# Both layers' set-up of the state-space tables re-ordered in a 2-layer hybrid decoder on eight cores

## The diff under test

- **Order.** Layer 0 is set up first and layer 1 beside unit 0. DVE: powers(0), the norm's two squares, B of layer 0 up to bbr and bbi, the eight `scale`, then the big products of layer 0, ssm steps of unit 0, then the powers and products of layer 1, with `y_skip(0)` ahead of the last complex product, then `setup_end` and the first `pool`. The other three `pool` go into the tail at m = 1, 3, 5.
- **PE.** Layer 0's transposes stand inside head(0) behind its fourth group, its spreading matmuls (into `pm`) between the bin pieces; layer 1's transposes and taps stand behind the out pieces, and its 8 spreading matmuls inside tail(0) by the table SPREAD. ACT's Toep copies follow them.
- **bf16 from DVE.** BTr, BTi and Cout are written in bf16 by the instruction that combines the products; ACT's casts go. The transposes are bf16 matmuls with a bf16 identity.
- **Tables through DRAM.** Both layers' tables are stored. Layer 0's are in SBUF for unit 0, are overwritten by layer 1's, and are loaded back ahead of unit 1; layer 1's are loaded in unit 2 as before. Stores of layer 0 are spread over SP's program.
- **SP and POOL.** X of unit 0 is loaded ahead of layer 1's constants; the copies of old state (o_psh, o_csh) move behind the tables; `load_x(1)` moves behind shuffle_y(0). POOL waits for X of unit 0 before it loads weights; the first GLU tiles no longer wait, as the temporaries moved (into X1, h2 and a_ff).

```diff
+SPREAD = [(0, 1), (2,), (3, 4), (5,), (6,), (7,), (), ()]
 # SP
+        store_e(0)
         shuffle_u(0)
-        e.wait_ge(s_set, 2)
-        load_x(1)
+        store_bc(0)
+        store_toep(0, s_ts[0])
         shuffle_y(0)
+        store_e(1)
+        store_bc(1)
+        e.wait_ge(s_set, 1)
+        load_x(1)
+        e.wait_ge(s_ts[1], 80)
+        load_tables(0, s_t0)
+        store_toep(1, s_tst)
+        e.wait_ge(s_tst, 16)
+        load_toep(0, s_t0t)
 # POOL
+        for q in range(4):
+            e.wait_ge(s_x[0][q], 32)
 # PE, head
+                if v == 0 and c == 4:
+                    turn_b(0)
 # PE, tail, behind z1
+                if v == 0:
+                    for k in SPREAD[m]:
+                        spread(1, k)
 # PE, program
-        setup(1)
         stats("n1", 0)
         head(0, -1)
-        setup(0)
+        taps(0)
         for i in range(4):
+            spread(0, 2 * i)
+            spread(0, 2 * i + 1)
             bin_piece(0, i)
         for i in range(4):
             out_piece(0, i)
+        turn_b(1)
+        taps(1)
         tail(0)
 # PE, spread of layer 1: half a PSUM tensor, free once ACT copied Toep k - 2
+                side(k % 2, s_tp, 8 + k + 1)
+                out = pside[:, k % 2, :]
 # ACT, tail, behind the three tanh
+                if v == 0 and m > 0:
+                    for i in SPREAD[m - 1]:
+                        toep_out(1, i)
 # DVE, tail, ahead of merge
+                if v == 0 and m in (1, 3, 5):
+                    pool(0, (m + 1) // 2)
 # DVE, program
-        setup(1)
+        setup_powers(0)
+        square("n1", 0, 6)
+        square("n1", 0, 7)
+        setup_b(0)
...
+        setup_powers(1)
+        setup_b(1)
+        for ri in range(2):
+            setup_bt(1, ri)
+        setup_cout(1, 0)
         y_skip(0)
+        setup_cout(1, 1)
+        setup_end()
+        pool(0, 0)
         tail(0)
```

More of the change, by code:

```diff
@@ L352, in build_program @@
     s_stc = sem("stcs_landed")
-    s_tst = sem("tables_stored")
+    s_ts = [sem("tables%d_stored" % l) for l in range(L)]
+    s_tst = sem("Toep1_stored")
+    s_t0 = sem("tables0_landed")
+    s_t0t = sem("Toep0_landed")
     s_tld = sem("tables_landed")
+    s_dt = sem("act_dt")
+    s_sml = sem("dve_sml")
     s_init = sem("dve_init")
@@ L493, in load_x @@
                 e.dma_start(out=X[v % 2][:, m, 0:nt], in_=src).then_inc(s_x[v % 2][m // 2], 16)
-        e.wait_ge(s_set, 1)
[L496 to L502, removed]
-        e.wait_ge(s_set, 2)
-        load_x(1)
-        shuffle_y(0)
+        store_e(0)
+        shuffle_u(0)
+        store_bc(0)
+        store_toep(0, s_ts[0])
+        shuffle_y(0)
+        store_e(1)
+        store_bc(1)
+        e.wait_ge(s_set, 1)
+        load_x(1)
+        e.wait_ge(s_ts[1], 80)
[3 more added lines that the diff above has]
+        load_toep(0, s_t0t)
+        for l in range(L):
+            e.dma_start(out=o_psh[l], in_=sp_raw[l, :, 1:15, :]).then_inc(s_out, 16)
+            e.dma_start(out=o_csh[l], in_=sc_raw[l, :, 1:2, :]).then_inc(s_out, 16)
         for u in range(NU):
@@ L527, in sp_program @@
             if v == NBLK - 1:
-                e.wait_ge(s_tst, 96)
                 e.wait_ge(s_hsn, 1)
                 e.wait_ge(s_pt, 4 * (v + 1))
[L532 to L537, removed]
+                load_tables(1, s_tld)
+                load_toep(1, s_tld)
             if v < NU and is_last(v):
@@ L634, in setup, with spread @@
             ins.then_inc(s_ptp, 1)
-            e.wait_ge(s_sel, 16)
-            e.wait_ge(s_kb, o + 1)
-            for k in range(8):
-                side(k % 2, s_tp, 8 * o + k + 1)
-                e.matmul(pside[:, k % 2, :], lhsT=Sel[:, k, :], rhs=Kb[:].rearrange("p g c -> p (g c)"), start=True, stop=True).then_inc(s_ptp, 1)
+        def spread(l, k):
+            if k == 0:
+                e.wait_ge(s_sel, 16)
+                e.wait_ge(s_kb, l + 1)
+            if l == 0:
+                if k == 0:
+                    e.wait_ge(s_up, 4)
+                elif k >= 3:
+                    e.wait_ge(s_tp, k - 2)
+                out = pmain[k % 3][:, 0, :]
+            else:
+                side(k % 2, s_tp, 8 + k + 1)
+                out = pside[:, k % 2, :]
+            e.matmul(out, lhsT=Sel[:, k, :], rhs=Kb[:].rearrange("p g c -> p (g c)"), start=True, stop=True).then_inc(s_ptp, 1)
         def stats(kind, u):
@@ new lines, in setup_cout @@
+        def setup_cout(l, ri):
+            pr, pi = PWr[:, :, 1:9], PWi[:, :, 1:9]
+            if ri == 0:
+                products(sC[l][:, 0], pr, sC[l][:, 1], pi)
+                if l > 0:
+                    e.wait_ge(s_pt, 4)
+                tt(Cout[:, :, 0, :], Z1[:], Z2[:], ALU.subtract).then_inc(s_dc, 1)
+                e.wait_ge(s_dc, tick())
+            else:
+                products(sC[l][:, 0], pi, sC[l][:, 1], pr)
+                stt(Cout[:, :, 1, :], Z1[:], -1.0, Z2[:], ALU.mult, ALU.subtract).then_inc(s_sd, 1)
+                e.wait_ge(s_sd, 8 * l + 8)
@@ L1384, in ssm_step, with y_skip @@
                     sample_state(v)
-        def y_skip(v):
+        def y_skip(v, ts=range(4)):
             cb = chunks(v)
-            for t in range(4):
+            for t in ts:
                 e.wait_ge(s_ysl[t], 128 * (v + 1))
```

330 lines of the change are left out of this document (185 added, 145 removed).

## The computation

```python
for l in range(DEPTH):                                   # 2 layers
    proj = rmsnorm(x, norm1_g[l]) @ w_in[l]              # u_pool | u_ssm | two gates
    y_pool, _ = pool_mixer(u_pool, ...)                  # causal means over 2/4/8/16 tokens, a small matmul
    y_s, _, _ = ssm_mixer(u_ssm, h0, A, log_dt, B, C, D) # below
    y_ssm = glu_out(y_s, w_glu[l])
    x = x + (sigmoid(g_pool) * y_pool + sigmoid(g_ssm) * y_ssm) @ w_out[l]
    x = x + conv_ffn(rmsnorm(x, norm2_g[l]), ...)
y = rmsnorm(x, norm_f_g)

def ssm_mixer(u, h0, A, log_dt, B, C, D):                # 32 groups: 16 channels, 64 complex states
    dt = exp(log_dt); ab = exp(A * dt)                   # depends on the weights alone
    bb = ((ab - 1) / A) * B                              # the same
    h[t] = ab * h[t-1] + bb @ u[t]                       # complex, over all tokens
    return real(C @ h) + D * u
```

## Where the time went without the edit

| | |
|---|---|
| runs of the kernel | 2058.98 us median of 3 (2054.85 to 2072.3) |
| the profiled execution | 2043.35 us; slowest core's span 2041.5 us (cores 2017.9 to 2041.5) |
| mean granted PE clock | 0.925 |
| busy share of the span | PE 84%, PE weight loads 54%, DVE 55%, ACT 30%, POOL 9% |
| DMA queues, share of 16 engines | POOL's 51.6%, SP's 12.3% |

### Profiler output for the unedited kernel

The page is one execution under the profiler, slowest core; times in us unless marked ns, Lnnn a source line. Parts: engine busy times, 40 slices in busy tenths (PEclk is TensorE's granted clock), DMA queues, the critical chain, the costliest instruction groups (busy, mean ns, idle before and its releaser), DMA issues.

```text
span 2041.5 us, 31299 instructions; the slowest of 8 cores (2017.9 to 2041.5 us)
## 1 busy us (share of the span) xinstructions
PE 1707.5 (84%) x11680; PEld 1093.9 (54%) x11680; DVE 1132.5 (55%) x1539; ACT 618.6 (30%) x784; POOL 182.5 (9%) x349
## 2 busy tenths in 40 slices
PE   0422239999999998899998799999989989998986
PEld 0111116666666665566655466666656656665644
DVE  7355344586345784446783346783455874556622
ACT  2626024333124332133332033333233322223311
POOL 0000001110110111010101010101101101100100
PEclk9565559999999998999999899999989989998988
DMA  7040524765894765995667995668667648664793
GB/s 173 18 116 0 114 37 84 127 107 105 162 189 82 143 105 90 203 225 98 118 102 95 99 210 102 120 103 141 101 177 137 108 82 154 122 127 72 107 87 97
DMA packets 140579, 236.78 MB, mean 116 GB/s; under 512 B 74832, under 2 KB 81232, under 8 KB 139600
## 3 DMA queue, kind: packets, MB, share of 16 engines
q0 software_dynamic: 49680, 167.53, 51.6%
q1 hardware_dynamic: 90752, 67.25, 12.3%
HBM read 370.53 MB, written 33.00 MB: 198 GB/s over the span
## 4 chain that ended last, share of the span: by engine, by line
PE 59%; DVE 15%; DMA 12%; issue 5%; ACT 4%; SPq 4%; DVEq 0%; ACTq 0%; POOL 0%; POOLq 0%
PE pm L787 12%; PE pm L792 10%; PE pm L725 9%; PE pm L809 8%; PE pm L756 5%; PE pm L667 5%; PE pm L734 4%; DMA ysT<-scr 4%; SPq L482 2%; DVE T L1042 2%; DVE cb L1045 2%; PE pside L651 2%; DMA scrx<-X 1%; DMA scr<-Y 1%; PE pside L706 1%
## 5 line engine op out<-in xcount | busy, mean ns | idle before, releaser
L787 PE MATMUL pm<-h,wr 128*128 128x346 bf16 (+1 forms) x2112 | 346.0, 316 | 22.9 <-DVE a_ff L1042 14.1
L809 PE MATMUL pm<-a_ff,wr 128*128 128x344 bf16 (+1 forms) x2112 | 322.0, 316 | 33.7 <-DMA wr<-down_tiles 23.1
L792 PE MATMUL pm<-h,wr 128*128 128x344 bf16 (+1 forms) x2112 | 335.3, 311 | 0.0
L1045 DVE SCALAR_TENSOR_TENSOR cb<-pm,vecs,cb 128x688 f32<-128x688 f32 (+1 forms) x264 | 247.7, 938 | 144.5 <-ACT cb L1009 94.5
L809 PEld LDWEIGHTS pm<-a_ff,wr 128*128 128x128 bf16 x2112 | 209.3, 99 | 145.4 <-issue 36.7
L787 PEld LDWEIGHTS pm<-h,wr 128*128 128x128 bf16 x2112 | 202.1, 98 | 143.2 <-issue 35.1
L792 PEld LDWEIGHTS pm<-h,wr 128*128 128x128 bf16 x2112 | 205.8, 97 | 109.4
L725 PE MATMUL pm<-h,wr 128*128 128x344 bf16 (+1 forms) x1536 | 248.8, 316 | 14.5 <-ACT tz L962 14.5
L1025 ACT ACTIVATE cb<-cb 128x688 f32<-128x688 f32 (+1 forms) x132 | 103.1, 781 | 337.2 <-DVE cb L1045 337.2
L725 PEld LDWEIGHTS pm<-h,wr 128*128 128x128 bf16 x1536 | 152.5, 100 | 95.9 <-issue 16.7
L734 PE MATMUL pm<-gy,wG 128*128 128x344 bf16 (+1 forms) x768 | 125.3, 313 | 53.2 <-ACT gy L941 49.2
(11 more groups left out here) (171 smaller groups left out, 1481.1 us busy)
## 6 DMA issues: line engine op xcount, KB each, us to landing
wr<-up_tiles POOLq DMA_DIRECT2D x132, 512.0 KB, 6.0
wr<-down_tiles POOLq DMA_DIRECT2D x66, 512.0 KB, 8.2
wr<-gate_tiles POOLq DMA_DIRECT2D x48, 512.0 KB, 8.8
wr<-u_tiles POOLq DMA_DIRECT2D x24, 512.0 KB, 6.2
wG<-glu_tiles POOLq DMA_DIRECT2D x48, 256.0 KB, 9.8
wr<-out_tiles POOLq DMA_DIRECT2D x24, 512.0 KB, 5.1
X<-x_tT SPq DMA_DIRECT2D x16, 344.0 KB, 12.5
scrx<-X SPq DMA_DIRECT2D x16, 344.0 KB, 15.0
```

The costliest lines, as they stand in the source:

```text
L787: ins = e.matmul(p_g[:, hi, 0:n + 2], lhsT=wt[:, k, 0:128], rhs=h2[:, k, hi * n:hi * n + n + 2], start=k == 0, stop=k == KT - 1)
L792: ins = e.matmul(p_v[:, hi, 0:n], lhsT=wt[:, k, 128:256], rhs=h2[:, k, 2 + hi * n:2 + hi * n + n], start=k == 0, stop=k == KT - 1)
L809: ins = e.matmul(pt[:, hi, 0:n], lhsT=wt[:, f % 16, :], rhs=a_ff[:, k, hi * n:hi * n + n], start=k == 0, stop=k == FT - 1)
L1045: return e.scalar_tensor_tensor(out=out, in0=a, scalar=s, in1=c, op0=op0, op1=op1)
```

## Measured

Run time went down by 5.3%.

The changed kernel takes 1955.1 us (median of 4 runs) against 2060.3 us for the kernel before; the ratio is 0.947, 95% interval 0.943 to 0.951. 1935 was forecast, with 1909 to 1965 as the range. One of the four runs, 2058.24 us, is in the slow state (one die at a mean granted clock of 0.86 to 0.87), and the ratios and all other medians here go by the fast runs alone, 1950.64 us for this kernel. The profiled execution took 1950.64 us; its slowest core's span is 1948.9 us (cores 1925.4 to 1948.9).

What follows compares the result with a forecast made beforehand. The first 292 us were taken as bound by a chain through DVE, ACT and PE; -59.2 - 59.0 - 19.1 + 13.8 = -123.5 turns 2043.35 us into 1920, and the median's 15.6 makes it 1935, range 1909 to 1965.

Steps and rivals of the forecast that it cites:

- The set-up: Start to y_skip: to first h -59.2 us, to first ssm step -59.0, ssm steps unchanged, last H to y_skip -19.1.
- The squares: DVE's squares of X ahead of the first stats: start at 25.7 us if X has landed, and take 1.65.
- Stats: 16 PE matmuls ahead of the first h: 2.4 us at full clock, 4.2 by the rule of a lower idle clock.
- the choice of the row: Clock for stats at the start: the row at 48 to 52 us, granted 1.00, preferred to 0.53 at 150 to 200.
- DVE as the bound before the tail: Last H to y_skip: DVE's layer 1 work, 21.3 + 21.0 = 42.3 us, covers the y shuffle; -19.1.
- The y shuffle's loads: SP's loads between last H and y_skip: end some 9 us ahead of DVE.
- The tail: Unit 0, first gp to last z1: waits on Toep copies, merge and squares add 13.8 us; bounds +3 and +22.
- The rival of a tail without waits: Unit 0's tail: ACT's copies fit between its tanh, +3 us instead of +13.8, total 1925; chance 0.12.
- The rest and the back-loads: Units 1 to 5 keep their work; layer 0's tables return through SP by 210 us, due about 277; nothing lost.
- the first rival: Tail 0 and unit 1's head: back-loads on SP's queue make weights late, +23.1 us, total 1958; chance 0.17.
- the run's 15.6: Whole run: the runs' median, 2058.98 us, lies 15.6 above the profiled execution; added to 1920, giving 1935.5.
- POOL's wait for X: Program start: POOL waits for X, which at 287 GB/s takes 9.8 us and lands at about 18.

Runs made afterwards that it cites:

- e4_warm: Changed kernel plus 56 unread matmuls on PE ahead of the first stats and 28 between layer 0's transposes; first h at 33.5 us against 34.0 in the mean.
- e8_skip_first: Changed kernel with y_skip(0) one complex product earlier, ahead of both products of C; first input matmul to output projection 164.1 us against 165.1.
- the first trace: Changed kernel's first profiled execution, 1950.64 us; the second is from its repeat with nothing edited, 1939.77 us, ratio 0.943 to the kernel before.
- e2_spread_early: Changed kernel with three spreads and two Toep copies ahead of the tail, later spreads a step behind their copies; 1931.79 us, ratio 0.939 to the kernel before.
- e9_best: Changed kernel with early spreads, added PE matmuls, split poolings, three Toep copies ahead of the tail, spreads between yp and gs; ratio 0.937 to the kernel before.
- e5_more_bytes: Changed kernel plus 7 unread 1 MB table copies on SP's queue behind layer 0's table load; gp to output projection 100.9 to 104.3 us.
- e6_no_x_wait: Changed kernel without POOL's wait for unit 0's X ahead of its first weights; first h at 43.8 us in the mean instead of 34.0.
- the first pair: First traces of kernel before and changed kernel, unit 0's projection at 353.5 and 237.0 us; the second pair repeats both unedited, 352.5 and 233.8.
- e10_some_bytes: Changed kernel plus 3 extra 1 MB table copies on SP's queue; gp to output projection 79.8 to 82.6 us on six cores, 85.5 on two.

## Looking back

### Why the prediction came out as it did

**The set-up** (-59.2, -59.0, 0, -19.1): the marks came at 33.42, 71.73, 104.39 and 146.74 where 33.0, 71.5, 104.2 and 146.5 were forecast. That the first one is so near is luck: inside it two terms missed and nearly cancelled. The squares came at 24.36 instead of 25.7, 0.8 of it because the constants landed earlier. Stats took 4.08 instead of 2.4. There the step that failed is the choice of the row: I took the granted clock of 1.00 in the earlier trace rows as that of an idle start. A nearer row was there, the same 16 matmuls behind 11.54 us of idleness in the kernel before (the granted clock is 0.65 from 84 to 90 us there):

```profile
84.87 4.12 PE L651 MATMUL pside<-sq,ones 128*128 128x344 bf16 x16 [11.54 <-ACT sq L875]
```

The changed kernel's stretch reads 1.00 as well, on core 7:

```profile
24.00:32.00 8.00, 4.08 (x16) 2.05 (x16) 6.13 (x22) 1.67 (x2) 0.00 (x0) 1.00 1.05 161
```

and 16 matmuls that take 2.5 at 2.4 GHz took 4.08 in it. e4_warm shows the cause: on the four cores on which the clock was still up behind busy matmuls, they take 2.49. The Trainium skill, "TensorE: Matmul & The Clock Gate", Part 1, What's actually happening, has the lower clock as the idle default; by that rule I had worked out 4.2, and the trace agrees with the rule.

**DVE as the bound before the tail** held in its sum, but the mark was placed on the wrong instruction: y_skip can come 7 us earlier and gain nothing at gs (e8_skip_first); it is the end of all products and the pooling behind them that counts. The y shuffle's loads landed 6 to 8 us ahead of y_skip, where some 9 were forecast.

**The tail** (+13.8) was mis-sized. Each wait was there with its size: 2.14, 1.93, 2.42 and 2.35 on Toep where 2.4, 2.2, 2.4 and 2.4 were summed, and 2.08 on the merge where 2.0. On core 3 the whole is +14.4 (76.6 against 62.2). What the sum put at nothing is the clock: a wait is paid a second time when the clock falls behind it. That made 4.1 us (80.7 against 76.6) on five cores of the first trace and three of the second, and two cores of the first had 0.81 besides. The mean over cores is 81.6 - 62.2 = +19.4 in the first trace and +16.5 in the second. The rival of a tail without waits, +3, is near what e2_spread_early and e9_best made of it: 67.1 and 64.1, that is +4.9 and +1.9.

**The rest and the back-loads** (0): no late weight in tail 0 or in unit 1's head, as summed; e5_more_bytes shows the first rival's mechanism at 7 MB more. That its size is near the price (20.65 against 23.1) is chance: the price was that of late down weights elsewhere. The tables of layer 0 landed at 199 to 206 us over the cores and were due at 278 to 288; 210 and 277 were forecast.

**The total.** At the output projection the mean change is -116.5 in the first pair and -118.7 in the second, against -123.5 forecast. From there on the two pairs differ: +19.7 in the first, -8.5 in the second. The whole then moved by -109.7 and -117.5 in the medians. Adding the run's 15.6 to the sum was sound, since the execution on which it was made was short by about that in its later units alone. 1950.64 lies 15 us above 1935.5: 7 are tail and stats, and the other 8 lie in later units, whose time differs from run to run. The waits that differ there are named above; which transfers collide in which execution was not tried.

**The start under load.** POOL's wait for X was taken in one clause, as what lets X land at about 18 (18.1 to 20.5 measured). It carries 9 us (e6_no_x_wait), and not by X alone: without it the constants come late as well.

### To carry to other kernels

A stall on PE can cost a second time, in slower matmuls behind it, and is priced with both; and a helper's work that is spread into a busy stage should be produced one step before it is used, so that the stage never meets it unfinished. Work moved beside other work is read from the last instruction that the next stage needs, not from the one whose name stands in the stage. And a prediction made on one execution should compare stage by stage with a second one, before any of the late units is counted as gain or loss.

### What was not expected of the hardware

The granted clock of 1.00 in a stretch at the program's start is no proof of speed: 16 matmuls took 4.08 us in it, and 2.49 on four cores of e4_warm, where others ran shortly before. A third level, 0.81, held on two neighbouring cores for most of a tail (cores 6 and 7 in the first trace, 2 and 3 in e2_spread_early and e8_skip_first, 4 and 5 in e10_some_bytes), while the other two cores of the die had 1.00 in most of theirs; in e2_spread_early it cost 8.3 and 9.3 us (75.5 and 76.4 against 67.1). The Trainium skill, "TensorE: Matmul & The Clock Gate", Part 1, Seeing it yourself, tells of a limit at 13/16 of the clock for a whole die under dense matmuls; the level agrees with 0.81, but here it held two cores at a time.
